# Each tile's output projection one step later, with two tiles' outputs after the loop

### Which function is being tuned?

```python
def reference(x, c, ...):                     # x: (4, 8192, 1024) f32
    shift, scale, gate = split(c @ w_ada + b_ada, 3)
    h = rms_norm(x, norm_g) * (1 + scale) + shift
    q, k, v, u, z = split(h @ w_in)           # 512, 512, 512, 512, 1024 columns
    q, k = rms_norm per head(q), rms_norm per head(k)   # 8 heads of 64
    a_out = chunk_attention(q, k, v, rel_bias)  # chunks of 64, own chunk and 8 to the left
    p_out = multiscale_pool(u, w_pool, pool_scale)  # trailing means over 2, 4, 8, 16 frames
    y = concat(a_out, p_out) * silu(z)
    return x + gate * (y @ w_out)
```

### What does the change do?

Step s now projects the output of tile s-3, from step 7 on; the pair in step 7 is gone. After the loop the outputs of tiles 33 and 34 are taken between the scores and values of tile 35. VectorE's order changes with it: in step 7 the residual comes after the third unit's bias, as in all later steps, and after the loop `y_pool` of tile 35 is moved ahead of the biases and tile 33's residuals go between them. The banks of a step stay what they were, except after the loop.

```diff
         def emitted(s):
-            if s < NHALO + 4:
-                return (NHALO, NHALO + 1) if s == NHALO + 3 else ()
-            return (s - 2,) if s - 2 < NT else ()
+            return (s - 3,) if s >= NHALO + 3 and s - 3 < NT else ()
...
         def out_bank(j, n):
-            if j >= LAST - 1:
-                return ((2, 0), (1, 3))[j - LAST + 1][n]
-            return at(("out1", "out0")[n] if j == NHALO + 1 else ("out0", "out1")[n], j)
+            if j >= LAST - 2:
+                return ((2, 0), (2, 0), (1, 3))[j - LAST + 2][n]
+            return at(("out0", "out1")[n], j + 1)
...
                 pv(b, 2)
-                for j in outs[1:]:
-                    outp(j, 0)
-                    outp(j, 1)
                 proj(a, 4, at("z0", a), "z0_mm", "z0_set", no(a))
...
             scores(LAST, 1)
+            outp(LAST - 2, 0)
             scores(LAST, 2)
             pv(LAST, 0)
             scores(LAST, 3)
+            outp(LAST - 2, 1)
             pv(LAST, 1)
             scores(LAST, 4)
             pv(LAST, 2)
+            outp(LAST - 1, 0)
             pv(LAST, 3)
-            outp(LAST - 1, 0)
+            outp(LAST - 1, 1)
             pv(LAST, 4)
-            outp(LAST - 1, 1)
...
-                if outs and not later(s):
-                    residual(outs[0], 0)
                 if a is not None and not by_dma(a):
                     scale_qT(a)
...
                 if outs:
-                    residual(outs[0], 0 if later(s) else 1)
+                    residual(outs[0], 0)
...
-                if len(outs) > 1:
-                    residual(outs[1], 0)
-                    residual(outs[1], 1)
...
             y_att(LAST - 1)
+            y_pool(LAST)
             add_bias(LAST, 2)
+            residual(LAST - 2, 0)
             add_bias(LAST, 3)
-            y_pool(LAST)
+            residual(LAST - 2, 1)
             add_bias(LAST, 4)
...
             corner(LAST, 1)
+            store(LAST - 2)
             store(LAST - 1)
```

More of the change, by code:

```diff
@@ L1094, in set_up @@
                     fold_gate(4 + k)
-            def later(s):
-                return len(emitted(s)) == 1
             for s in range(NHALO + 1, LAST + 1):
@@ L1149, in _ @@
                     add_bias(b, 4)
-                if outs and later(s):
+                if outs:
                     residual(outs[0], 1)
                 set_up(s, 7)
-                if len(outs) > 1:
-                    residual(outs[1], 0)
-                    residual(outs[1], 1)
                 gate_z(a, 0)
```

### What does the profiler show before the change?

The page is one execution under the profiler, slowest core; times in us unless marked ns, Lnnn a source line. Parts: engine busy times, 40 slices in busy tenths (PEclk is TensorE's granted clock), DMA queues, the critical chain, the costliest instruction groups (busy, mean ns, idle before and its releaser), DMA issues.

```text
span 701.0 us, 17468 instructions; the slowest of 8 cores (693.1 to 701.0 us)
## 1 busy us (share of the span) xinstructions
PE 631.0 (90%) x5948; PEld 347.6 (50%) x5948; DVE 486.9 (69%) x644; ACT 372.2 (53%) x654; POOL 231.4 (33%) x255
## 2 busy tenths in 40 slices
PE   0466798876999999999999999999999999999986
PEld 0132555443555555555555555555555555555553
DVE  5445648585677677777777777777777777777764
ACT  0213364553565566666666666666666666666552
POOL 1124332273433333333333333333333333333220
PEclk9867999998999999999999999999999999999998
DMA  7999994046134455444454544444444545443422
GB/s 229 302 228 273 282 238 140 24 151 193 63 100 114 127 130 129 129 130 129 129 130 129 130 129 129 130 129 130 128 130 128 129 129 130 98 99 97 98 82 96
DMA packets 98092, 98.45 MB, mean 140 GB/s; under 512 B 75347, under 2 KB 78931, under 8 KB 97878
## 3 DMA queue, kind: packets, MB, share of 16 engines
q1 hardware_dynamic: 89318, 75.84, 41.2%
q0 software_dynamic: 8688, 21.50, 10.8%
HBM read 68.21 MB, written 16.78 MB: 121 GB/s over the span
## 4 chain that ended last, share of the span: by engine, by line
PE 79%; DMA 6%; DVE 4%; issue 3%; ACT 2%; SPq 2%; POOL 2%; DVEq 0%; ACTq 0%; POOLq 0%
PE bank L418 38%; PE bank L544 16%; PE bank L427 7%; PE Sc L497 7%; PE O L520 7%; DMA sb_Wb<-w_in 3%; DMA sb_shared<-w_ada 2%; SPq L263 1%; PE bank L464 1%; POOL sb_rq L1186 1%; PE O L580 1%; DMA sb_xr<-xo 1%; DVE sb_Wob L1023 1%; DVE sb_shared L976 1%; POOL sb_rq L1192 1%
## 5 line engine op out<-in xcount | busy, mean ns | idle before, releaser
L418 PE MATMUL bank<-sb_Wb,sb_hT 128*128 128x512 bf16 x1352 | 314.7, 383 | 13.8 <-DMA sb_Wb<-w_in 5.8
L418 PEld LDWEIGHTS bank<-sb_Wb,sb_hT 128*128 128x128 bf16 x1352 | 125.7, 98 | 156.2 <-issue 21.1
L815 ACT ACTIVATE sb_shared<-sb_shared 128x1024 bf16<-128x1024 f32 x96 | 101.6, 1058 | 126.1 <-DVE sb_shared L976 125.6
L976 DVE TENSOR_TENSOR sb_shared<-Sc,sb_biasT 128x1024 f32<-128x1024 f32 x95 | 116.3, 1224 | 29.9 <-PE Sc L497 26.1
L544 PE MATMUL bank<-sb_Wob,sb_late 128*128 128x512 bf16 x496 | 122.2, 391 | 2.3 <-DVE sb_Wob L1023 1.8
L812 ACT ACTIVATE sb_shared<-Sc,sb_bcol 128x256 bf16<-128x256 f32 x252 | 99.0, 480 | 10.3 <-PE Sc L497 10.3
L956 DVE SCALAR_TENSOR_TENSOR sb_shared<-sb_shared,bank 128x512 f32<-128x512 f32 x64 | 43.9, 688 | 75.8 <-ACT sb_shared L792 75.8
L1186 POOL TENSOR_TENSOR sb_rq<-sb_ssq,sb_mhalf 128x8 f32<-128x8 f32 x32 | 79.1, 2471 | 50.8 <-DVE sb_ssq L913 50.8
L1202 POOL DMA_DIRECT2D out<-sb_xr x31 | 19.3, 622 | 197.4 <-DVE sb_xr L1003 197.4
L1192 POOL TENSOR_TENSOR sb_rq<-sb_ssq,sb_mhalf 128x8 f32<-128x8 f32 x36 | 66.0, 1833 | 22.1 <-DVE sb_ssq L919 22.1
L544 PEld LDWEIGHTS bank<-sb_Wob,sb_late 128*128 128x128 bf16 x496 | 45.1, 100 | 53.2 <-issue 8.6
(11 more groups left out here) (86 smaller groups left out, 573.9 us busy)
## 6 DMA issues: line engine op xcount, KB each, us to landing
sb_xt<-xo SPq DMA_DIRECT2D x32, 512.0 KB, 4.2
sb_xr<-xo SPq DMA_DIRECT2D x32, 512.0 KB, 5.0
out<-sb_xr POOLq DMA_DIRECT2D x31, 512.0 KB, 3.6
sb_shared<-w_ada SPq DMA_DIRECT2D x16, 512.0 KB, 12.6
sb_Wb<-w_in POOLq DMA_DIRECT2D x6, 512.0 KB, 15.5
sb_xr<-w_out SPq DMA_DIRECT2D x6, 512.0 KB, 5.7
sb_xt<-xh SPq DMA_DIRECT2D x4, 512.0 KB, 13.8
sb_shared<-w_uT SPq DMA_DIRECT2D x4, 512.0 KB, 9.2
```

Of the source, the lines that this page charges most:

```text
L418: m = pe.matmul(bank[b][:, :], lhsT=hT[j % 3][:, kc, :], rhs=Wb[:, kc, n * 512:(n + 1) * 512], start=(kc == 0), stop=(kc == 7))
L815: act.activation(out=pT[n % NPT], in_=sbb[(biased(j, u) - 1) % 2], func=AF.Exp).then_inc(S["p_set"], 1)
L976: dve.tensor_tensor(out=sbb[(n - 1) % 2], in0=S_[:].rearrange("p a b -> p (a b)"), in1=biasT[:, u - 2, :], op=ALU.add).then_inc(S["s_biase ...
```

### What were the times without the change?

| what | before |
|---|---|
| time, median of 3 executions (lowest to highest) | 705.12 us (701.94 to 710.64) |
| the profiled execution: its own time, and the span of its slowest core | 702.51 us, 701.0 us |
| PE busy | 631.0 us (90%) |
| DVE busy | 486.9 us (69%) |
| ACT busy | 372.2 us (53%) |
| share of PE in the chain that ended last | 79% |
| `outp`, L544: 496 matmuls, busy, mean of one | 122.2 us, 391 ns |
| `residual`, L1003: 64 adds, busy, mean of one | 43.7 us, 682 ns |
| store of a tile from `xr`, from issue to landing | 3.6 us |
| PE's busy tenths, slices 9 to 11 and the last two of 40 | 7, 6, 9 and 8, 6 |

### What was predicted before the run?

The prediction took TensorE to bound the steady steps, with the gains in step 7 and after the loop: 3.6 + 1.0 + 1.5 = 6.1 us, so 705.12 becomes 699.0 us, range 694.0 to 704.5 us.

### What happened to the run time?

Faster: a run takes 1.1% less time than it did.

The changed kernel takes 702.41 us against 708.87 us, medians of 20 executions each. The ratio is 0.9889, with a 95% interval of 0.9847 to 0.9931: faster by 1.1%, about 7.8 us of 705.12. The medians include executions in which cores of one die ran at a lower clock, and the ratio still holds a few of them; in the nine executions of each kernel in which every core's mean clock was 0.96 or more (those of the kernel before ran beside the experiments), the median falls from 702.6 to 696.5 us, by 6.1 us.

A forecast was written before the change was run, and what follows sets the result against it.

The forecast's parts named there:

- Steady steps give nothing: Steps before the tail: TensorE is full, 17.90 us in 17.90 us; one output replaces another, so nothing gained or lost.
- Tile 5's output leaving step 7: Step 7: one output of 16 matmuls, 5.98 us on the chain, moves behind the loop; gain counted as 3.6 us.
- a lowered clock after a pause: Step 7: the rest of the 5.98 us beyond about 3.66 us, not won because the z projection pays it.
- The third bias held up by the residual: Step 7, VectorE: bias of 1.16 us on the chain behind the residual; putting it ahead gains about 1 us.
- After the loop, counted as 1.5 us: Tail: added 3.66 us nearly fits 3.76 us of idle TensorE; most of 2.0 us lowered clock returns; net 1.5 us.
- The clock came back as forecast: Tail: tile 34's halves, 3.47 and 2.22 us, win back most of 2.0 us lost to the lowered clock.
- VectorE's two more residual adds: Tail, VectorE: these adds take part of the clock time won back, leaving net 1.5 us.
- The feared way to slower: xr reload holds up the queue issuing transposes: half a microsecond in each of 28 steps, 713 us; chance of slower 0.02.

### Why was the prediction right, and where its sum was off?

The prediction was 699.0 us from 705.12, faster by 0.9%; the measured ratio, 0.9889, is faster by 1.1%, 697.3 us by it, inside the stated range of 694.0 to 704.5 us. Its account was that one output moves out of step 7, where it lies on the chain, into TensorE's idle time after the loop, where the low clock also comes back. That is the main cause of the measured outcome. On the median of the cores the stretch of step 7 falls from 29.25 to 23.12 us, by 6.1 us, while the part behind the last pool matmul goes from 21.90 to 21.22 us though it holds 16 matmuls more.

Steady steps give nothing: right. 27 steps took 479.77 us before and 479.67 us after, in the median. The depth of three by itself brings nothing either: with depth three and the new step 7, but the extra output in step 35 and not after the loop, step 7 kept its 22.4 to 25.6 us, step 35 paid 7.1 us on five of six cores, and the ratio to the kernel before was 1.0001 (0.9940 to 1.0062).

Tile 5's output leaving step 7, counted as 3.6 us: too small. The prediction counted two halves at the full clock and gave away the rest of the 5.98 us that this output took on the chain, as "a lowered clock after a pause, which the z projection that moves up will pay instead". That step failed. From the start of this output to the start of the z projection (which follows it) the kernel before took 3.6 to 6.0 us, median 4.7 us over the cores. After the change the z projection in its place ran at 1.7 to 1.9 us on seven of eight cores; only on core 3, from whose trace the prediction was made, did it take 3.5 us (3.34 us of it on the chain). So the lowered clock was mostly not handed on. Of the two pauses ahead of this place, the one before the scores (1.0 to 1.2 us on every core) is gone after the change; that this is why fits the traces but was not tested alone. And it is not always so: in the four runs that have the new step 7, the z projection took 3.1 to 3.5 us on 7 of the 28 cores with a mean clock of 0.96 and more. Those seven had waited 2.1 to 2.7 us ahead of the transposes, the others 1.8 us at most. Core 3 is the longest of the eight in this stretch, before and after, so one core was a poor guide to the size.

The third bias held up by the residual, counted as 1.0 us: right in size. From the start of that residual to the scores of unit 4 the cores took 2.5 to 2.6 us before and 1.4 to 1.7 us after, 1.1 us less in the median. But it is no gain of its own. With only that order changed and both outputs still in step 7, the stretch was 28.4 to 31.6 us on four cores of one execution, median 31.4, and so no shorter than the 29.25 us before: the second output then waited 1.79 us for the bank that the first one's second residual had to leave. Only without the second output is the earlier bias worth something. 4.7 and 1.1 us make 5.8 of the 6.1 us; the rest was not traced.

After the loop, counted as 1.5 us (the added output nearly free in TensorE's idle time, 2.0 us of lowered clock won back, less two residual adds): 0.7 us. The mechanism is shown from both sides. With tile 33's output cut from 16 matmuls to 2, the end took 21.3 us, as long as with it: TensorE then waited for 3.2 us and more in place of 2.0 to 2.4 us, and on five of six cores ran tile 34's first half slower (on core 3 in 3.34 us, not 1.73 us). With that output in one piece behind the last tile's scores and its values of unit 3, the end took 26.8 us and the whole gain was gone (ratio 1.0010, interval 0.9960 to 1.0061). The clock came back as forecast: on core 3 tile 34's halves took 1.73 us each, where they had taken 3.47 and 2.22 us, 2.2 us less. What was not seen is that the last tile's values of unit 4 now stand behind both halves, so that the transposes of its y wait 1.3 us for VectorE, a wait that the kernel before did not have. VectorE's two more residual adds, which the prediction named as the cost, show up in no wait of TensorE there. Whether unit 4's values ahead of the second half would win that wait back was not tried.

The feared way to slower, the xr ring of three that reloads a step later, cost nothing: the 27 steps are as long as before to 0.1 us.

By medians the parts make 6.1 + 0.7 + 0.1 = 6.9 us; the ratio is 7.8 us, with an interval of 4.9 to 10.8 us. The two undershoots (1.1 and 0.1 us) and the one overshoot (0.8 us) nearly cancelled, which is why 6.1 us forecast came so close: the account was right, the closeness of the sum was in part luck.

### What carries over to other kernels?

An engine that is full in the steady loop and waits after it has room at the end: work taken from the loop and put between the pieces of the last dependent chain was free here, and the same work behind most of that chain cost 5.6 us. Before pricing a second unit of work in a full step, look at which buffer it takes over and how late its last reader is queued: here 3.56 us of matmuls cost 7.06 us on five of six cores and 5.4 us on the sixth. Read the size of a stretch on all cores, not only the slowest one.

The rule of the Trainium skill's page "Perfetto Trace Analysis", section "Matmuls", is that independent matmul groups should rotate through different PSUM banks, so that the read-out of one overlaps the next. The trace with two outputs in step 35 agrees: the group that came back to a bank right after its first use waited 1.79 us for the residual.

### What did the runs show of the hardware that was not expected?

TensorE's granted clock fell without a long pause. With tile 33's output left behind the scores, PE was busy for 3.97 of 7.40 us, its longest wait was 1.7 us, and the granted clock of that stretch was 0.75: part of it ran at 1.2 GHz, not 2.4. With the output between the scores it was busy for 6.13 of 6.82 us at a clock of 1.00.

The same step can fall on either side. In step 7 of the changed kernel core 0 had waited 1.60 us before the transposes and ran the z projection in 1.73 us; core 3 had waited 2.41 us and took 3.34 us for it. The rows of core 0's chain:

```profile
165.62 0.61 PE bank L400 x8
166.22 0.33 PE Sc L495 x8
166.56 0.36 PE O L518 x8
166.91 1.73 PE bank L416 x8
```

Nor does the length of the wait settle it. With the second output put into step 35, all eight cores waited 1.79 us ahead of it, after matmuls without a pause. On five of them the 16 matmuls then took 5.3 us at a granted clock of 0.68; on cores 4, 5 and 7 they took 3.6 us at a clock of 1.00. Core 7's row, beside 5.27 us on core 3:

```profile
665.92 3.61 PE bank L544 x16
```
